# Twenty-four bias table writes placed in another stretch of an eight-core fp32 layer

### What is the reference?

```python
h = rmsnorm(x, norm_pre_w)
dq, dk, dv, gq, gk, gv, g_lr, mq, gate = split(h @ w_in)
a     = dilated_attention(dq, dk, dv, rel_bias)      # 12 heads of 64; bias by distance on the logits
o_gla = gla_attention(gq, gk, gv, log_alpha(g_lr))   # 4 heads, keys 128, values 256
o_mem = memory_attention(mq, rmsnorm(mem), w_mem_kv) # 4 heads
y     = (concat(a, o_gla, o_mem) * silu(gate)) @ w_out
x     = x + rmsnorm(y, norm_post_w)
```

### What was edited?

The 24 writes are attached to other units. Before, they stand ahead of the loads of the 24 consecutive units 38 to 61, one to a unit; after, one stands ahead of every third unit's load from `FIRST["m0"] + 8` on, that is at units 84, 87, ... 153, among the sections `m1` to `m7` and `w0` to `w6`. Nothing else differs.

```diff
-SPREAD_AT = {UNITS.index(u): n for n, u in enumerate(FILL[6:6 + 2 * N_DIL])}
+SPREAD_AT = {FIRST["m0"] + 8 + 3 * n: n for n in range(2 * N_DIL)}
```

### What does the profiler show before the change?

The page is one execution under the profiler, slowest core; times in us unless marked ns, Lnnn a source line. Parts: engine busy times, 40 slices in busy tenths (PEclk is TensorE's granted clock), DMA queues, the critical chain, the costliest instruction groups (busy, mean ns, idle before and its releaser), DMA issues.

```text
span 679.5 us, 10556 instructions; the slowest of 8 cores (670.8 to 679.5 us)
## 1 busy us (share of the span) xinstructions
PE 641.9 (94%) x3874; PEld 570.8 (84%) x3874; DVE 275.6 (41%) x473; ACT 354.8 (52%) x675; POOL 390.4 (57%) x333
## 2 busy tenths in 40 slices
PE   4898999899989999999999999999989999999894
PEld 3687988688878888888899989999979999989672
DVE  3798635435662222222402322411224243342687
ACT  4788646536854444444543645546454343343574
POOL 1443335546746566666555566567775576666473
PEclk9999999999989999999999999999989999999898
DMA  7998347876525555555544445546546443455681
GB/s 216 303 288 274 86 107 158 192 195 169 165 71 166 168 172 173 171 166 174 171 141 145 153 154 170 171 123 197 170 130 178 127 124 101 139 147 191 187 262 62
DMA packets 65350, 113.18 MB, mean 167 GB/s; under 512 B 11687, under 2 KB 17895, under 8 KB 65300
## 3 DMA queue, kind: packets, MB, share of 16 engines
q1 hardware_dynamic: 62608, 106.51, 53.1%
q0 software_dynamic: 2000, 4.79, 2.4%
q10 hardware_dynamic: 692, 1.22, 0.6%
HBM read 111.39 MB, written 6.99 MB: 174 GB/s over the span
## 4 chain that ended last, share of the span: by engine, by line
PE 78%; DVE 6%; ACT 6%; DMA 5%; issue 3%; SPq 1%; POOL 0%; DVEq 0%; ACTq 0%
PE ps L1471 23%; PE ps L1424 5%; PE ps L1425 5%; PE ps L1426 5%; PE ps L1406 4%; PE ps L1382 4%; PE ps L1381 4%; PE ps L1380 4%; PE ps L1410 4%; PE ps L1407 4%; DMA xtb<-in_x_t 3%; ACT w_hi L699 2%; DMA w_raw<-in_w_units 2%; PE ps L1601 1%; PE ps L1592 1%
## 5 line engine op out<-in xcount | busy, mean ns | idle before, releaser
L625 POOL TENSOR_TENSOR w_lo<-w_raw,w_hi 128x512 fp32r<-128x512 f32 x237 | 313.3, 1343 | 210.1 <-ACT w_hi L699 208.5
L699 ACT ACTIVATE w_hi<-w_raw 128x512 fp32r<-128x512 f32 (+1 forms) x314 | 187.3, 623 | 157.3 <-PE ps L1426 49.0
L1471 PE MATMUL ps<-hTa_hi,w_hi 128*128 128x352 f32 (+1 forms) x352 | 94.4, 350 | 1.5 <-DVEq L1072 1.3
L1001 DVE TENSOR_TENSOR w_lo<-w_raw,w_hi 128x512 fp32r<-128x512 f32 x61 | 57.3, 943 | 85.5 <-ACT w_hi L699 85.4
L1471 PE MATMUL ps<-hTa_lo,w_hi 128*128 128x352 f32 (+1 forms) x352 | 89.2, 335 | 0.0
L1424 PE MATMUL ps<-w_hi,hTa_hi 128*128 128x256 f32 x288 | 81.7, 284 | 0.6 <-POOL w_lo L625 0.5
L1471 PE MATMUL ps<-hTa_hi,w_lo 128*128 128x352 f32 (+1 forms) x320 | 81.0, 335 | 0.0
L1425 PE MATMUL ps<-w_lo,hTa_hi 128*128 128x256 f32 x288 | 80.5, 280 | 0.0
L1426 PE MATMUL ps<-w_hi,hTa_lo 128*128 128x256 f32 x288 | 80.4, 279 | 0.0
L1471 PEld LDWEIGHTS ps<-hTa_hi,w_hi 128*128 128x128 f32 x352 | 58.9, 193 | 7.2 <-DVE vhl L1108 1.7
L1471 PEld LDWEIGHTS ps<-hTa_lo,w_hi 128*128 128x128 f32 x352 | 59.4, 192 | 0.0
(11 more groups left out here) (252 smaller groups left out, 1210.4 us busy)
## 6 DMA issues: line engine op xcount, KB each, us to landing
w_raw<-in_w_units SPq DMA_DIRECT2D x274, 256.0 KB, 3.3
w_raw<-in_x_units SPq DMA_DIRECT2D x32, 256.0 KB, 2.8
xta<-in_x_t SPq DMA_DIRECT2D x16, 384.0 KB, 7.2
bias_tables<-bias_rows SPq DMA_DIRECT2D x12, 320.0 KB, 7.0
over_v<-in_w_units SPq DMA_DIRECT2D x14, 256.0 KB, 4.0
w_raw<-in_w_units SPq DMA_DIRECT2D x16, 192.0 KB, 8.2
tab<-bias_tables POOLq DMA_DIRECT2D x12, 256.0 KB, 3.6
xtb<-in_x_t SPq DMA_DIRECT2D x16, 128.0 KB, 9.2
```

The lines of the kernel that those rows point to most:

```text
L625: pool.tensor_tensor(low(u), raw(u), r32(w_hi[:, u % PARTS, :]), ALU.subtract).then_inc(lo_pool, 1)
L699: act.activation(dst[:, 0:n], src[:, 0:n], ACT.Copy).then_inc(hi_done, 1)
L1471: mm = pe.matmul(out_, wt, (thi, tlo)[part], start=first and n == 0 and opens, stop=final and n == len(passes) - 1 and closes)
```

### How fast was the old version?

| | before |
|---|---|
| median of 3 runs | 682.34 us (679.59 to 684.08) |
| the profiled execution's own time | 681.24 us |
| its span on the slowest core, core 5 | 679.5 us |
| spans of cores 0 to 7 | 677.2, 671.8, 670.8, 675.7, 673.7, 679.5, 674.4, 677.0 us |
| mean granted clock of cores 0 to 7 | 0.984 to 0.989 |
| TensorE busy on core 5 | 641.9 us, 94% |
| ScalarE, GpSimd, VectorE busy | 354.8, 390.4, 275.6 us |
| the 24 writes of `bias_tables` | issued from 90.2 to 155.5 us, 2.2 to 9.5 us to landing |
| their readers (`tab`) | issued from 469.3 us on |
| mean HBM traffic | 174 GB/s over the span |

### Faster or slower?

Slower: a run takes 0.81% more time than it did.

The change makes the kernel slower: 685.18 us (median of 20 runs) against 680.13 us (median of 20 runs), ratio 1.0081, 95% interval 1.0063 to 1.0098. The forecast was 680.3 us. The chip sometimes runs one die at a lower clock; executions in which it did are left out of every ratio here.

A forecast was written before the change was run, and what follows sets the result against it. The prediction took TensorE to bound the kernel in both places. From 682.3 us it subtracted 2 us won back in the GLA heads, counting no wait in the new place, for 680.3 us, range 676 to 685 us.

The forecast's parts named there:

- TensorE bounds both places: GLA heads and row products: TensorE sets the pace, busy 146.89 of 147 us in the row products.
- The heads win back their stall: GLA heads, 90 to 160 us: core 5 wins back at most 4.6 us, the slowest core about 2.3, taken as 2.
- the 4.6 us allowed for: Core 5, GLA heads: most it can win back, 3.1 - 0.3 us of TensorE idle time plus 1.8 us of clock.
- cores 0 and 7 to be late for other reasons: Cores 0 and 7 end at 677.2 and 677.0 us whatever the writes do, limiting the gain to about 2.3 us.
- I count no wait: 0 to 1 us: Row products: loads land later, but no head's chain stands behind ScalarE, so the writes cost 0 to 1 us.
- The traffic: Row products: the writes add about 42 GB/s to 163, 205 in all, near the old stretch's 184 to 216.
- The high parts made ahead: Row products: high parts are made five units ahead of use, a reason to count no wait.
- The other side: Row products: late loads eat the eight slots' lead, TensorE runs dry, clock dips; about 687 us; slower by over 1%: 0.07.

### Why was the prediction wrong, point by point?

The forecast was a gain of 2 us (680.3 us); measured was a loss of 0.81%, 685.18 us against 680.13 us. The forecast started from a median of 3 runs, 682.3 us; over 20 runs the kernel before takes 680.13 us, so the error in the change is larger than the distance of the two times: -2 us against +5 us.

**The main cause.** 5.9 MB of table writes, run among loads whose lead is short, make some loads land later than that lead allows, and TensorE then waits for the product's unit. With the writes left out the row products took 130.0 us on every core, with them 131.9 to 138.2 us; with half of each write, at the same units, 130.0 us again. With them the loads of core 6 land in 5.6 us at the median instead of 2.9, the slowest in 8.6, and TensorE idles 4.63 us instead of 0.11.

How short the lead is follows from the pace. While the row products run, TensorE uses a unit in about 1.6 us: from the first to the last of the 24 writes, 69 units, it took 110 to 116 us. In the GLA heads the first and last of 24 consecutive units are 61 to 65 us apart, 2.7 to 2.8 us each. A slot comes free when the unit eight places earlier has been used, so there are seven units between that and its next turn: about 19 us of lead in the old place and 11 us in the new. Loads landed even later in the old place (medians of 5.9 to 8.4 us on the eight cores from 90 to 160 us, where they land in 2.7 to 2.9 after the change), and yet no product waited for its unit there; the loss came through ScalarE, which waited for the loads ahead of steps of the heads.

In the new place the means would not foretell a wait either: 11 us, less 5.6 us to landing, less 2 us for high part and remainder, leaves 3 to 4 us. The waits come where a slow load meets a short lead, for the units are not alike: a unit of x rows gives TensorE 12 products of 0.23 us, 2.8 us, a unit of value weights 6 of 0.12 us, 0.7 us. On core 6 a slot came free at 259.43 us with only two units of x rows among the next seven. Its next product was due 9.0 us later, and the issue of the write, 7.45 us to landing and the two steps behind it took 10.0 us.

**TensorE bounds both places: right.** It was busy over 99% of the row products before, and every wait that the writes added there showed in the length of the stretch.

**The heads win back their stall: right in kind, too small in size.** On core 5 a load that landed late held ScalarE up ahead of the head's exponential, as the prediction had it. The heads shrank there from 76.4 to 72.5 us, 3.9 us against the 4.6 us allowed for. But the prediction took 2 us for the kernel, because it held cores 0 and 7 to be late for other reasons. For core 0 that was so (heads 72.5 us before, 71.9 after), for core 7 it was not: its heads took 77.9 us before and 71.9 after, by the same stall, a load of 9.09 us ahead of the exponential. Over many executions the kernel without any writes took 3.6 us less (677.13 against 680.68 us at the medians), so this term was 3.6 us rather than 2.

**"I count no wait: 0 to 1 us" in the new place: the step that failed.** It cost 8.0 us of the slowest core's span: 683.0 us with the writes there, 675.0 us with none. The traffic was forecast well (205 GB/s; 198 to 204 were measured from 198 to 345 us), but it was compared with the two busiest windows of the old stretch, 184 to 216 GB/s over 41 us; over the whole of it, 90 to 160 us, the cores carried 163 to 186 GB/s. And the comparison was of rates alone. The old stretch carried its rate while a slot had 19 us of lead, and even there it cost 3.6 us. The question was how much lead is left at 1.6 us a unit. The high parts made ahead are no answer: ScalarE makes them from the loads (four units ahead by `AHEAD`, not five) and waits for these itself. From 200 to 340 us on core 6 it waited 0.2 us for loads before and 39.2 us after (21.1 + 18.1).

**The metric is a maximum.** In the new place the mean core lost 134.0 - 130.0 = 4.0 us in the profiled execution, the worst one 8.2 us. Over all runs the mean span is 5.0 us above that without writes (677.1 against 672.1) and the slowest 8.0 us. On the worst core, counted from the start of one product to the start of the next, the waits cost 6.7 us and the fallen clock behind the longest of them 1.6 us.

**The other side was named rightly:** late loads that eat the lead of the eight slots, TensorE dry for 1 to 3 us at a time (on core 6 the longest idle time was 2.4 us, the others 1 us and less) and a clock that dips; the time given for it was 687 us, measured 685.18. It got a chance of 0.07 for a loss of over 1%, and the loss is 0.81%.

**What it was not.** Not mainly a queue of SyncE's that holds loads up: with the same writes on ScalarE's queue the kernel was still 0.54% slower than before (0.25 to 0.82) and the loads of core 6 landed in 5.3 to 5.5 us. Not something special to the row products: with the writes 79 units later these were back at 130.0 us and TensorE idled 5.7 us in the stretch of the dilated heads' values instead, 0.62% slower in all. Not the size of a single write: cut into three pieces, one ahead of each unit, the row products took 134.1 us in the mean, against 134.0 with whole writes, and the kernel was 0.41% slower than before (0.14 to 0.68).

**What stays open.** With each write issued behind its load instead of ahead of it the loss was 0.33% (0.12 to 0.55), against 0.81% (0.63 to 0.98); the row products of its profiled execution were only 0.9 us shorter in the mean. The order may be worth something; how much, the runs don't settle: they were timed beside different runs of the kernel before, and with the writes in thirds, again ahead of the loads, the loss was also only 0.41%. Whether whole writes at half the pace would cost nothing, as half writes at the full pace do, was not tried. Nor was it tried whether the bytes or the number of packets weighs: half of each write halves both.

### What carries over to other kernels?

Before work is moved under a stretch where "the DMA has room", turn the room into time: the slots less one, times the time of one unit, less the landing time under the added traffic, less the steps between the load and its use. Take the slowest landing and the place where the units are used fastest, not the means: here the means left 3 to 4 us, and TensorE still waited. Look at what the first stage behind the loads waits for: as long as it waits for the engine behind it there is lead to spend, and what is spent is free until it is gone; half the writes cost nothing that could be measured here, all of them 8 us. The waits for loads on that stage (39.2 us with all of the writes, 16.1 us with half) show how near the edge is before TensorE shows anything. On a metric that is the slowest of eight cores, price such a wait by the worst core, and ask of every late core whether the thing that is being moved is what makes it late.

### What did the runs show of the hardware?

- DRAM-to-DRAM table writes weigh more on the DMA engines than their bytes say. On core 6 from 204 to 320 us the share of the 16 engines rose from 0.54 at 167 GB/s to 0.78 at 200 GB/s: 44% more time for 20% more bytes. With the writes on ScalarE's queue the profile keeps the two apart. From 200 to 345 us on core 6 the writes' 5.90 MB took 23.1% of the 16 engines' time and the loads' 23.28 MB 55.9%, 1.6 times as much for a byte (1.5 times on core 0, 1.2 times on core 3). Before the change, SyncE's queue took 53.1% for 23.86 MB. So most of the added time is that of the writes' own packets.
- The eight cores, with the same program, lost from 1.9 to 8.2 us in the row products of one execution.
- An idle time of 2.41 us of TensorE was followed by a granted clock of 0.90 over the 17 us around it, with eight 512-column products 0.43 us apart instead of 0.23, that is at the lower of the two levels (1.2 instead of 2.4 GHz).
